# Second input projection by two-tile units of seven block products, and short constant products in the matrix memory's first items

**Trace summary.** One profiled execution on the slowest core, in us unless ns is written; L12 is line 12 of the kernel. 1 busy time (PEld: TensorE's weight loads), 2 busy tenths in 40 slices (PEclk: granted clock), 3 DMA queues, 4 the chain that ended last, 5 costly groups with the idle time before them and its releaser, 6 DMA issues. The chain is left out here.

```text
span 3296.7 us, 46743 instructions
## 1 busy us (share of the span) xinstructions
PE 3038.9 (92%) x19440; PEld 2220.6 (67%) x19440; DVE 1602.8 (49%) x2237; ACT 1038.6 (32%) x1559; POOL 554.2 (17%) x531
## 2 busy tenths in 40 slices
PE   7999889898999999999999998999899979887886
PEld 6778568886787887887788786666678753333333
DVE  5666445455877777345454454555544341111113
ACT  4333333233433334233433324555432121000000
POOL 0121012121565555110000000000001001111110
PEclk9999999999999999999999999999999989999997
DMA  3332341214222224554222223000164459999997
GB/s 132 122 134 92 138 141 34 75 32 148 82 77 77 85 88 145 184 172 158 82 78 83 77 90 112 18 28 23 41 243 155 166 226 402 424 423 424 423 419 306
DMA packets 139897, 523.98 MB, mean 159 GB/s; under 512 B 19904, under 2 KB 52352, under 8 KB 120616
## 3 DMA queue, kind: packets, MB, share of 16 engines
q1 hardware_dynamic: 97840, 397.38, 32.4%
q0 software_dynamic: 36576, 112.27, 9.4%
q10 hardware_dynamic: 5272, 11.35, 0.9%
HBM read 436.87 MB, written 101.87 MB: 163 GB/s over the span
## 5 line engine op out<-in xcount | busy, mean ns | idle before, releaser
L53 PE MATMUL in_acc<-in_x_hi,in_w_hi 128*128 128x512 f32 x432 | 174.8, 405 | 16.9 <-DVE in_x_lo L1267 14.9
L4209 DVE TENSOR_TENSOR ex_h<-ex_ap,ex_s 128x256 f32<-128x256 f32 x34 | 14.4, 424 | 336.0 <-ACT ex_s L4175 336.0
L55 PE MATMUL in_acc<-in_x_hi,in_w_lo 128*128 128x512 f32 x432 | 169.4, 392 | 0.0
L54 PE MATMUL in_acc<-in_x_lo,in_w_hi 128*128 128x512 f32 x432 | 169.2, 392 | 0.0
L53 PE MATMUL ff_acc<-ff_rest,have_w_hi 128*128 128x512 f32 x400 | 157.9, 395 | 1.5 <-DVE have_w_lo L1850 1.5
L55 PE MATMUL ff_acc<-ff_rest,have_w_lo 128*128 128x512 f32 x400 | 157.0, 392 | 0.0
L54 PE MATMUL ff_acc<-ff_rest,have_w_hi 128*128 128x512 f32 x400 | 155.9, 390 | 0.0
L53 PE MATMUL ff_acc<-have_early,have_w_hi 128*128 128x512 f32 x368 | 144.7, 393 | 7.1 <-PEq L30 5.5
L55 PE MATMUL ff_acc<-have_early,have_w_lo 128*128 128x512 f32 x368 | 143.9, 391 | 0.0
L54 PE MATMUL ff_acc<-have_early,have_w_hi 128*128 128x512 f32 x368 | 143.8, 391 | 0.0
L1844 DVE TENSOR_TENSOR have_w_lo<-have_w_raw,have_w_hi 128x1024 fp32r<-128x1024 f32 (+1 forms) x56 | 64.3, 1148 | 125.3 <-ACT have_w_hi L1537 125.3
(11 more groups left out here) (749 smaller groups left out, 7571.3 us busy)
## 6 DMA issues: line engine op xcount, KB each, us to landing
wide_b_lo<-in_w SPq DMA_DIRECT2D x24, 2048.0 KB, 39.9
wide_a_lo<-in_ew SPq DMA_DIRECT2D x46, 1024.0 KB, 38.2
wide_a_hi<-in_w SPq DMA_DIRECT2D x22, 2048.0 KB, 35.8
wide_b_hi<-in_w SPq DMA_DIRECT2D x22, 2048.0 KB, 36.5
wide_w<-in_ew SPq DMA_DIRECT2D x22, 1024.0 KB, 38.2
have_w_raw<-in_w_in SPq DMA_DIRECT2D x37, 512.0 KB, 3.6
have_w_raw<-in_w_down SPq DMA_DIRECT2D x32, 512.0 KB, 3.9
s_proj<-in_o_buf POOLq DMA_DIRECT2D x30, 512.0 KB, 3.0
```

Source lines behind the costliest of these rows:

```text
L53: pe.matmul(out, w_hi, x_hi, start=first, stop=False, skip_group_check=reopened)
L54: pe.matmul(out, w_hi, x_lo, start=False, stop=False, skip_group_check=reopened)
L55: return pe.matmul(out, w_lo, x_hi, start=False, stop=last, skip_group_check=reopened)
L4209: nc.vector.tensor_tensor(h[:, :], ap_[:, FE:2 * FE], s1[:, :], ALU.mult).then_inc(h_ready, 1)
```

**Timings so far.**

| What | Value |
|---|---|
| Time, median of 3 runs | 3313.19 us (3312.52 to 3317.52) |
| Profiled execution, its own time | 3298.4 us |
| Its span | 3296.7 us |
| TensorE (PE) busy | 3038.9 us, 92% of the span |
| VectorE (DVE) busy | 1602.8 us, 49% |
| ScalarE (ACT) busy | 1038.6 us, 32% |
| GpSimd (POOL) busy | 554.2 us, 17% |
| Granted TensorE clock, mean | 0.971 |

**Computes.**

```python
# second block: 37 tiles of 128 output columns (4672 columns, laid out in tiles)
IN_SPLITS = (D_RNN, D_RNN, Q_LORA, KV_LORA, QK_ROPE, D_MODEL, D_MODEL)
...
def rmsnorm_2(x, g):
    xf = x.astype(jnp.float32)
    y = xf * lax.rsqrt(jnp.mean(xf * xf, axis=-1, keepdims=True) + EPS)
    return (y * g.astype(jnp.float32)).astype(x.dtype)
...
def rg_lru(x, wa, ba, wx, bx, lam):
    ...
    r = jax.nn.sigmoid(jnp.einsum("bsnk,nkj->bsnj", xb, wa).reshape(B, S, C) + ba)
    i = jax.nn.sigmoid(jnp.einsum("bsnk,nkj->bsnj", xb, wx).reshape(B, S, C) + bx)
    log_a = -LRU_C * r.astype(jnp.float32) * jax.nn.softplus(-lam.astype(jnp.float32))
    a = jnp.exp(log_a)
    mult = jnp.sqrt(-jnp.expm1(2.0 * log_a))
    b_in = x.astype(jnp.float32) * i.astype(jnp.float32) * mult
    ...
```

**Patch.** A new stage replaces `norm_dense_stage` and `LruSide` in the second projection. Tiles 0 and 1 are computed as before, with the late half of the tokens in a new order of channel blocks (`LATE`). Tiles 2 to 35 are taken as 17 units of two tiles. In a unit, six of the eight channel blocks (three pairs) go through seven block products (`P1` to `P7`, three blocks each) and the other two blocks through four plain products (`Q11`, `Q22`, `Q21`, `Q12`). The operand sums of the weights are formed on GpSimd (`combine`), those of the tokens (`t_hi`, `t_lo`) once at the start on ScalarE and VectorE, and the results are combined on VectorE (`take_...`). Tile 36 comes last: its low half is formed without the token blocks that the sums have overwritten, with nine matmuls more (48 and 9). The recurrence is placed between the steps of the units. In the matrix memory, short matmuls on constants are added ahead of and in the first two items. The core of the diff:

```diff
@@ -410,7 +410,9 @@
 
             keep_clock(pe, st_ps[:, :], C, 6)
             pe.wait_ge(v_loaded, 64)
+
             turn_values(0)
+            keep_clock(pe, num[:, 0, :], C, 1, P)
             turn_values(1)
             for i, (h, c) in enumerate(items):
                 if i + 1 < len(items):
@@ -419,9 +421,15 @@
                     pe.wait_ge(qk_loaded[3], 16)
                 if h == 0 and c < 3:
                     turn_keys(2 * c)
+                    if i < FILL_FROM:
+                        keep_clock(pe, num[:, i, :], C, 1, P)
                     turn_keys(2 * c + 1)
                     turn_values(2 * c + 2)
+                    if i < FILL_FROM:
+                        keep_clock(pe, num[:, i, :], C, 1, P)
                     turn_values(2 * c + 3)
+                if i < FILL_FROM:
+                    keep_clock(pe, num[:, i, :], C, 1, FILL)
                 if i == FILL_FROM:
                     pe.wait_ge(cols_ready, 1)
                 if i >= FILL_FROM:
...
+def second_projection_stage(nc, src, w, order, eps_col, V, C, out, inner_rows, have, lru_w, hg, positions, trig, kpe_at):
...
+    KT, NT, NU, NS, CW = DT, len(order), (len(order) - 1) // 2, 3, 3 * P
+    BANK_A, BANK_B, BANK_C, BANK_D = 0, 2, 1, 3
+    A11, S2, A12, S3, S1, CLB, CLA, A22, S4 = range(9)
+    P1, P2, P3, Q11, P4, P5, Q22, P6, Q21, P7, Q12 = range(1, 12)
+    U2, C11, U3, UC, C22, C21, C12 = range(1, 8)
+    split = lambda u, c: 9 * (u - 1) + c + 1
+    done = lambda u, x: 11 * (u - 1) + x
+    took = lambda u, x: 7 * (u - 1) + x
+    IN_RING = (A11, S2, A12, S3, S1, CLB, A22, S4)
+    LAST_USE = {A11: P1, S2: P2, A12: P3, S3: P4, S1: P5, CLB: Q21, A22: P6, S4: P7}
+    kept_units = [u for u in range(1, NU) if u % 2 == 1 or u >= 2 * DT]
+    kept_at = {u: n for n, u in enumerate(kept_units)}
...
+        LATE = [0, 4, 1, 5, 2, 6, 3, 7]
+        T2_AT, T3_AT, T1_AT = 0, NS, 2 * NS
+        LAST_PIECES = ((4, P3, 0, 3), (5, P4, 3, 3), (0, P5, 6, 2))
...
+            def load_unit(u):
+                if u > 1:
+                    sp.wait_ge(q_lo, split(u - 1, A22))
+                sp.dma_start(w_raw[:, 1, :], w[order[2 * u + 1]]).then_inc(raw_b, 16)
+                if u > 1:
+                    sp.wait_ge(q_lo, split(u - 1, S4))
+                sp.dma_start(w_raw[:, 0, :], w[order[2 * u]]).then_inc(raw_a, 16)
...
+            def keep_p1(u):
+                act.wait_ge(used, done(u, P1))
+                if u == 1:
+                    act.wait_ge(ss_ready, 1)
+                else:
+                    act.wait_ge(taken, took(u - 1, C22))
+                nc.scalar.copy(p1, acc[:, BANK_A, :]).then_inc(p1_kept, 1)
...
+            for k in LATE[:6]:
+                late_high(k)
+            act.wait_ge(ss_ready, 1)
+            nc.scalar.activation(rms[:, :], gate[:, 0, 0:DT], ACT.Sqrt, bias=C[:, eps_col:eps_col + 1], scale=1.0 / DM).then_inc(rms_ready, 1)
+            act.wait_ge(mean_2_ready, 1)
+            nc.scalar.activation(rms[:, :], mean_2[:, :], ACT.Sqrt, bias=C[:, eps_col:eps_col + 1], scale=1.0 / DM).then_inc(rms_ready, 1)
+            for k in LATE[6:]:
+                late_high(k)
...
+            pairs = lambda hi_of, lo_of, at: [(hi_of[:, at + kk, :], lo_of[:, at + kk, :]) for kk in range(NS)]
+            whole = lambda hi_of, lo_of: [(hi_of[:, k, :], lo_of[:, k, :]) for k in (3, 7)]
+            STEPS = (
+                (P1, BANK_A, A11, pairs(x_hi, x_lo, 0), True, None), (P2, BANK_B, S2, pairs(t_hi, t_lo, T2_AT), True, t2_split),
+                (P3, BANK_A, A12, pairs(x_hi, x_lo, 4), False, None), (Q11, BANK_A, CLA, whole(x_hi, x_lo), False, None),
+                (P4, BANK_B, S3, pairs(t_hi, t_lo, T3_AT), False, t3_split), (P5, BANK_C, S1, pairs(t_hi, t_lo, T1_AT), True, t1_split),
+                (Q22, BANK_D, CLB, whole(late_hi, late_lo), True, None), (P6, BANK_B, A22, pairs(late_hi, late_lo, 0), True, t4_split),
+                (Q21, BANK_B, CLB, whole(x_hi, x_lo), False, None), (P7, BANK_C, S4, pairs(late_hi, late_lo, 4), False, None),
+                (Q12, BANK_C, CLA, whole(late_hi, late_lo), False, None))
+
+            opened = {P1: (1, C11), P2: (2, C21), P5: (3, C12), Q22: (4, C22)}
+            read = {P4: U2, P6: U3, P7: UC}
+            for u in range(1, NU):
+                for x, bank, c, tokens, opens, tokens_split in STEPS:
+                    pe.wait_ge(q_lo, split(u, c))
+                    if x in opened:
+                        if u == 1:
+                            pe.wait_ge(acc_free, opened[x][0])
+                        else:
+                            pe.wait_ge(taken, took(u - 1, opened[x][1]))
+                    if x in read:
+                        pe.wait_ge(taken, took(u, read[x]))
+                    if x == P3:
+                        pe.wait_ge(p1_kept, u)
+                    for n, (front, back) in enumerate(tokens):
+                        if u == 1 and tokens_split is not None:
+                            pe.wait_ge(tokens_split, n + 1)
+                        ks = slice(n * P, (n + 1) * P)
+                        mm = split_matmuls(pe, acc[:, bank, :], cell(w_hi, u, c)[:, ks], cell(w_lo, u, c)[:, ks], front, back,
+                                           opens and n == 0, n == len(tokens) - 1, True)
+                    mm.then_inc(used, 1)
+                    if x == Q21 and u % 2 == 1 and u < 2 * DT:
+                        n = u // 2
+                        pe.wait_ge(gate_w_loaded[n % 2], 16 * (n // 2 + 1))
+                        pe.wait_ge(conv_ready, n + 1)
+                        if n:
+                            pe.wait_ge(sig_done, 2 * n)
+                        else:
+                            pe.wait_ge(rstd_ready, 2)
+                        for j in range(2):
+                            for h in range(2):
+                                mm = pe.matmul(gate[:, 2 * j + h, :], gate_w[n % 2][:, j, :], xc[:, h * HALF:(h + 1) * HALF], start=True, stop=True)
+                        mm.then_inc(gate_ready, 1)
...
+            for h, bank in ((0, BANK_A), (1, BANK_B)):
+                pe.wait_ge(taken, took(NU - 1, (C11, C21)[h]))
+                for j, (slot_, _, k0, n) in enumerate(LAST_PIECES):
+                    pe.wait_ge(q_lo, split(NU - 1, S4) + j + 1)
+                    for k in range(n):
+                        ks = slice(slot_ * CW + k * P, slot_ * CW + (k + 1) * P)
+                        at = k0 + k
+                        if h == 0 or at >= NS:
+                            front, back = ((x_hi, x_lo), (late_hi, late_lo))[h]
+                            mm = split_matmuls(pe, acc[:, bank, :], w_hi[:, ks], w_lo[:, ks], front[:, at, :], back[:, at, :], at == 0, at == KT - 1)
+                        else:
+                            split_matmuls(pe, acc[:, bank, :], w_hi[:, ks], w_lo[:, ks], x_hi[:, at, :], x_lo[:, at, :], at == 0, False)
+                            split_matmuls(pe, acc[:, bank, :], w_hi[:, ks], w_lo[:, ks], t_hi[:, T1_AT + at, :], t_lo[:, T1_AT + at, :], False, False)
+                mm.then_inc(last_ready, 1)
...
+            def take_u2(u):
+                dve.wait_ge(used, done(u, P2))
+                dve.wait_ge(p1_kept, u)
+                if u > 1:
+                    dve.wait_ge(taken, took(u - 1, C12))
+                tt(u2, acc[:, BANK_B, :], p1, ALU.add).then_inc(taken, 1)
...
+            def take_c11(u):
+                dve.wait_ge(used, done(u, Q11))
+                before_first(u)
+                tt(part(target(u)[0], 0), acc[:, BANK_A, :], rstd[:, 0:HALF], ALU.mult).then_inc(taken, 1)
+
+            def take_u3(u):
+                dve.wait_ge(used, done(u, P4))
+                if u > 1:
+                    dve.wait_ge(taken, took(u - 1, C21))
+                tt(u3[:, :], acc[:, BANK_B, :], p1, ALU.add).then_inc(taken, 1)
+
+            def take_uc(u):
+                dve.wait_ge(used, done(u, P5))
+                dve.wait_ge(taken, took(u, U3))
+                tt(p1, acc[:, BANK_C, :], u3[:, :], ALU.add).then_inc(taken, 1)
+
+            def take_c22(u):
+                before_second(u)
+                dve.wait_ge(used, done(u, Q22))
+                dve.wait_ge(taken, took(u, UC))
+                tt(part(target(u)[1], 1), acc[:, BANK_D, :], p1, ALU.add).then_inc(taken, 1)
+
+            def take_c21(u):
+                dve.wait_ge(used, done(u, Q21))
+                second = target(u)[1]
+                tt(part(second, 0), acc[:, BANK_B, :], u3[:, :], ALU.add).then_inc(taken, 1)
+                dve.wait_ge(taken, took(u, C21))
+                tt(second, second, rstd[:, :], ALU.mult).then_inc(tile_done, 1)
+
+            def take_c12(u):
+                dve.wait_ge(used, done(u, Q12))
+                dve.wait_ge(taken, took(u, U2))
+                first = part(target(u)[0], 1)
+                tt(first, acc[:, BANK_C, :], u2, ALU.add).then_inc(taken, 1)
+                dve.wait_ge(taken, took(u, C12))
```

(92 more changed lines are left out.)

**Estimate beforehand.** The prediction took TensorE to set the pace in the second projection, with no idle time mid-stage. It summed 3313.2 - 33.5 + 8 = 3287.7 us, called 3287 us, between 3278 and 3301 us.

**Outcome.** Faster: a run takes 0.74% less time than it did.

The changed kernel took 3286.07 us (median of 4 runs, 3284.13 to 3290.1) beside 3315.36 us for the kernel before (3312.52 to 3320.76). The ratio is 0.9926, with a 95% interval of 0.9906 to 0.9947: 18 to 31 us faster. Timed again (experiment 3) it took 3287.88 us beside 3306.92 us, ratio 0.9939 (0.9917 to 0.9961). The profiled executions took 3298.4 and 3284.13 us. That of the kernel before is one of its short ones, so the two traces differ by 14 us, about half of the first measured difference.

A forecast was written before the change was run, and what follows sets the result against it.

The forecast's parts named there:

- the 25.5 us that the sum had for it: Second projection: gain of 33.5 us from fewer matmuls, less 8 us for waits and the start.
- The count of matmuls: Second projection: 1632 matmuls instead of 1776, 144 fewer at 0.233 us each, saving 33.5 us at most.
- The waits and the start: Second projection: short accumulator waits of about 0.3 us a unit, 5 us, plus 3 us forming token sums first.
- The matrix memory, "zero": Matrix memory: short constant products fit mostly into waits, and return a microsecond or cost one: zero.
- The feared way to a slower kernel: Second projection: VectorE falls behind, TensorE waits over 2 us a unit, 5 us at the ends: 3320 us; slower, chance 0.04.
- the forecast 15 or 16: Second projection: VectorE work per unit rises to 15 or 16 us of some 22 us, recurrences included.
- the 85% that it allowed for GpSimd's part: Second projection: with GpSimd adding weight blocks and slowing it, VectorE may reach 85% busy.

The follow-up runs named there:

- experiment 3: The whole change, unaltered, timed once more beside the kernel before: 3287.88 us beside 3306.92 us, ratio 0.9939 (0.9917 to 0.9961).

**Why the time came out as predicted, though two terms were wrong.**

The prediction was 3287 us; 3286.07 and 3287.88 us were measured. The main cause of the gain is the smaller count of matmuls in the second projection: 1632 instead of 1776. With nine put back into each of the 17 units, all the rest kept, the kernel took 3311.54 us, 24 to 25 us more. The constant matmuls in the matrix memory are probably a second cause within the changed kernel: with them taken out it took 3293.96 and 3294.67 us.

That the time was met within a microsecond is luck. The forecast was a gain of 26 us on 3313.2 us. Measured were 29 us beside a kernel before at 3315.36 us, and 19 us in a later session, where the kernel before took 3306.92 us. The stage gave 11 to 15 us of the 25.5 us that the sum had for it, so the rest of the measured gain came from elsewhere, in part from a kernel before that ran long in the first session.

**The count of matmuls: right.** The prediction took 144 x 0.233 = 33.5 us. Its 0.233 us is a mean that takes in the recurrence's own, more widely spaced matmuls. In the trace before, the spacing at full clock in the projection was 0.2268 us, which makes 32.7 us.

**The waits and the start, 5 + 3 = 8 us: about half of what they are.** The traces give the stage as 440.6 us before and 425.3 us after, a gain of 15.3 us instead of 25.5. Worked out from the starts of TensorE's matmuls in the two traces, the 17.4 us that are missing against 32.7 are, within a microsecond:

- 8.6 us of stops before the product P6 in eight of the units (0.5 to 1.5 us each beyond a normal spacing), where the prediction had 5 us;
- 2.8 us of stops in the first unit (0.5 and 2.3 us beyond a normal spacing), as the prediction's 3 us for the start;
- 3.3 us for which it had no term: 2.5 us of matmuls at the lower clock (about 25 of them instead of 12, most 0.427 us apart; some nine come right after the longer stop of the first unit, the rest in the stage's opening, where the clock was low for a time in both kernels), and 0.8 us because the second matmul behind each stop started 0.31 us after the first, at full clock;
- about 3.5 us because the mean spacing at full clock rose from 0.2268 to 0.2291 us, for which it had no term either.

The kind of wait was as forecast: P6 opens an accumulator anew, and it may be written only when VectorE has read it. In seven of the eight units VectorE comes to that read from two steps of the convolution, in the last from work on angles. The cause of most of the wait is GpSimd. With its additions left out, the stops before P6 were gone in all eight units, the stage took 412.5 us, and the kernel 3278.91 us, 7 to 9 us less. Where an addition started first, VectorE's instructions of 1024 columns with two inputs in SBUF took longer: the scan 3.00 us instead of 2.29, a step of the convolution 1.83 to 2.11 instead of 1.28. Where the step started first, it kept 1.28 us, and the addition took 1.59 to 2.10 us instead of 1.02. In the seven units the two steps were 6.8 us longer in all, and TensorE stopped for 7.5 us. The Trainium skill, page "SBUF — State Buffer", section "SBUF: two separate sides", says that VectorE and GpSimd share one pair of ports, held for a whole instruction, and that a VectorE instruction with two SBUF inputs needs it. The trace agrees: of such a pair the one begun later was the one that took longer, and the sum that reads one operand from PSUM stayed at 0.68 us under an addition.

**The matrix memory, "zero": wrong for the changed kernel.** The prediction read one trace, in which the clock was down there for only a few microseconds. Without the constant products the new stage's kernel took 3293.96 and 3294.67 us (medians of 10 and 12 runs), with them 3286.07 and 3287.88 us (4 and 6 runs): 6 to 9 us. The first lay between 3280 and 3325 us, the second between 3284 and 3293, so the medians alone are a weak witness. The traces are a stronger one. Two traces without them, of runs at 3298.9 us, show TensorE at 1.2 GHz (granted clock 0.50) from 380 to beyond 410 us, and the stage behind starting 13 to 15 us later than in the two traces of the whole change; the feed stage behind that one was still 8 to 14 us late. Ahead of the fall stood short matmuls with waits of 0.5 to 1.2 us between them. The constant products cut most of these waits to 0.3 and 0.45 us (one of 1.2 us, for a DMA, stayed), and all five traces with them, on either version of the projection, show a clock of 1.00 from 380 to 390 us.

Whether the kernel before loses its time in the same place is not shown. Its matrix memory is the same code, and in the session of 17 runs those of a mean clock below 0.970 took 3311.8 us on average (12 runs) against 3300.8 us for the others. But its one trace, of a run at 3298.4 us, has the clock down there for only some 3 us, and the constant products added to it alone gave 3303.01 us beside 3305.01 us, ratio 0.9995 (0.998 to 1.0011), less than 6 to 9 us. So their share in the first measured 29 us is not settled; the 11 to 15 us of the stage are.

**The feared way to a slower kernel, VectorE behind in each unit and TensorE waiting over 2 us in it (3320 us), did not happen.** TensorE waited about 1 us in every second unit: VectorE had 80% of the stretch filled, not all. That is some 17.7 of 22.2 us a unit, more than the forecast 15 or 16 and within the 85% that it allowed for GpSimd's part.

Still open is the wider spacing of 0.2291 us. It was 0.2289 us with GpSimd's additions left out and 0.2288 us with the nine matmuls put back, so neither the additions nor the waits make it. Nor is it spread evenly: in all five traces with 87 matmuls a unit, the products P1 and Q12 kept 0.2267 us, while P3 and Q22 took 0.231 us.

**What to carry to other kernels.**

Where TensorE is the limit, a block product less is worth its matmuls times their spacing at full clock; price the helpers by how late the slowest queue comes to the next accumulator, and do not let an addition on GpSimd start just ahead of VectorE's two-input work on that path. One trace shows one execution: where short matmuls are separated by short waits, look at the spread of the times and at the mean clocks of several runs before calling the stretch free. Short fillers in such waits cost nothing measurable here (3303.01 beside 3305.01 us), and no trace with them had the slow stretch.

**What the runs showed of the hardware.**

- In two traces the granted clock fell to 0.50 behind short matmuls with waits of 0.5 to 1.2 us between them, and it stayed there for some 37 us although TensorE was shown 81 to 100% busy in each 10 us. In a third, of the kernel before, with waits of 0.7 and 1.05 us at the same place, it was down for some 3 us.
- TensorE stood still for 2.0 to 2.1 us in the projection's first unit in four traces. In two of them some 3 us of matmuls at 0.427 instead of 0.227 us followed 1 us later, in the other two none did.
- Of a GpSimd addition (384 columns, 1.02 us) and a VectorE instruction of 1024 columns with two SBUF inputs, the later one grew: the step of the convolution from 1.28 to as much as 2.11 us, or the addition to as much as 2.10 us. Before each scan an addition took 1.95 us, begun behind VectorE's instruction before the scan, which kept its 1.22 us; the scan then took 3.00 instead of 2.29 us.
